# Two layers written out, with own orders of the first and the last stage, and the fourth sum ahead of the copy in every pair

### What is the reference?

```python
def rmsnorm(x, g):
    return x * rsqrt(mean(x * x) + EPS) * g
def half_ffn(x, g, w_gu, w_down):
    gate, up = split(rmsnorm(x, g) @ w_gu, 2)
    return x + 0.5 * ((silu(gate) * up) @ w_down)
for l in range(2):
    x = half_ffn(x, ffn1_norm[l], ffn1_w_gu[l], ffn1_w_down[l])
    x, state[l] = x + token_mix(rmsnorm(x, mix_norm[l]))   # three kinds of attention, caches
    x = half_ffn(x, ffn2_norm[l], ffn2_w_gu[l], ffn2_w_down[l])
y = rmsnorm(x, final_norm)
```

### What was edited?

- The loop over the two layers is written out on every engine; the gains of both layers are loaded once, at the start.
- The first stage of the first layer has an order of its own (`open_all`): x is loaded and split in natural order, 0 to 3 and then 4 to 7; the squares are made on ScalarE between the high parts and no longer ahead of the stage on GpSimd and VectorE; the weights of pair 1 go between the token sums; the parked product is in other banks and copied later; the product with ones comes one pair later.
- The first stage of the second layer takes the order of the second half's: product with ones right after the whole pair, square root and reciprocal early.
- The last phase of the last layer makes no split of x, no token sums and no weight blocks for a next layer. ScalarE squares each tile and scales it by the final gain, then starts a square root of a spare column; the outputs are then products of x and `rstd` alone, six on VectorE and two on GpSimd (before: five and three).
- In every pair ScalarE makes the high part of S4 before it copies the first product out of its bank (before: after it). In first phases S4 goes before S2.
- In the output projection, the squares of ScalarE come after the high parts of the token sums.

```diff
+def opens_all(l, p):
+    return l == 0 and p == 0
+
+
+def is_last(l, p):
+    return l == DEPTH - 1 and p == 2 * PHASES - 1
+
...
-def made_after(p, u):
-
+def made_after(p, u, last=False):
+
+    if last:
+        return [unit for unit in made_after(p, u) if unit[0] == "down"]
     if u <= 10:
...
-            order += [("up", p, 1, role) for role in ("A11", "S1", "A12", "S2", "S4")]
+            order += [("up", p, 1, role) for role in ("A11", "S1", "A12", "S4", "S2")]
...
+        FIRST_BANKS = (X_OF[0], Y_OF[0], Z_OF[0], 2 * SUM_PAIR)
 
...
             sp.dma_start(raw[0][:, :], w_stream[0]).then_inc(raw_loaded[0], 16)
-            for j in range(1, KD, 2):
-                sp.dma_start(x[:, ORDER[j], :], x_in[:, ORDER[j], :]).then_inc(x_loaded[ORDER[j]], 16)
-                if j == 3:
-                    sp.dma_start(raw[1][:, :], w_stream[1]).then_inc(raw_loaded[1], 16)
+            sp.dma_start(raw[1][:, :], w_stream[1]).then_inc(raw_loaded[1], 16)
+            for m in range(KD // 2, KD):
+                sp.dma_start(x[:, m, :], x_in[:, m, :]).then_inc(x_loaded[m], 16)
             for c in range(2, RAW):
                 sp.dma_start(raw[c][:, :], w_stream[c]).then_inc(raw_loaded[c], 16)
-            later_chunks = w_stream[RAW:STREAM].rearrange("(l c) p w -> l c p w", c=CHUNKS)
-            with sp.Fori(0, DEPTH) as l:
-                for c in range(CHUNKS):
+            for l in range(DEPTH):
+                for c in range(CHUNKS if l < DEPTH - 1 else CHUNKS - RAW):
                     sp.wait_ge(lo_split, nth(lo_split, l, LAST_OF[c] + 1))
-                    sp.dma_start(raw[c % RAW][:, :], later_chunks[l, c]).then_inc(raw_loaded[c % RAW], 16)
+                    sp.dma_start(raw[c % RAW][:, :], w_stream[l * CHUNKS + c + RAW]).then_inc(raw_loaded[c % RAW], 16)
...
@@ -753,6 +761,53 @@
                     act.wait_ge(sq_sum, nth(sq_sum, l, k * KD + j))
                 nc.scalar.activation(sq[:, :], x[:, m, :], ACT.Square).then_inc(sq_one, 1)
 
+            def first_square(j):
+
+                places = (sqacc[:, :], sq[:, :], early[:, 0, :], early[:, 1, :], gate[:, :], sq[:, :], early[:, 0, :], early[:, 1, :])
+                if j >= 5:
+                    act.wait_ge(sq_sum, j - 3)
+                nc.scalar.activation(places[j], x[:, j, :], ACT.Square).then_inc(sq_sum if j == 0 else sq_one, 1)
+
+            def open_all(l, p):
+
+                count_whole()
+                bulk_hi(l, 0, 0, t1_made, t1_hi_set)
+                make_hi(l, ("up", p, 1, "A11"))
+                make_hi(l, ("up", p, 1, "S1"))
+                for j in range(4):
+                    first_square(j)
+                bulk_hi(l, 0, 1, t2_made, t2_hi_set)
+                make_hi(l, ("up", p, 1, "A12"))
+                copy_s1(l, p, 1, 0, True)
+                make_hi(l, ("up", p, 1, "S4"))
+                make_hi(l, ("up", p, 1, "S2"))
+                copy_p5(l, p, 1, 0, True)
+                bulk_hi(l, 0, slice(2, 4), t4_made, t34_hi_set)
+                park(l, p, FIRST_BANKS)
+                make_hi(l, ("up", p, 1, "S3"))
+                make_hi(l, ("up", p, 2, "A11"))
+                for j in range(4, KD):
+                    first_square(j)
+                make_hi(l, ("up", p, 1, "A22"))
+                make_hi(l, ("up", p, 2, "A12"))
+                make_hi(l, ("up", p, 2, "S1"))
+                copy_u2(l, p, 1, 0)
+                make_hi(l, ("up", p, 2, "S2"))
+                copy_s1(l, p, 2, 0)
+                make_hi(l, ("up", p, 2, "S4"))
+                make_hi(l, ("up", p, 2, "S3"))
+                root(l, N_UP1)
+                copy_p5(l, p, 2, 0)
+                make_hi(l, ("up", p, 3, "A11"))
+                make_hi(l, ("up", p, 2, "A22"))
+                silu(l, p, 1, 0)
+                hidden_hi(l, p, 1, 0, tile_of(p, 1))
+                make_hi(l, ("up", p, 3, "A12"))
+                make_hi(l, ("up", p, 3, "S1"))
+                copy_u2(l, p, 2, 0)
+                make_hi(l, ("up", p, 3, "S2"))
+                up_cycle(l, p, 2)
+
             def bulk_hi(l, which, t, made, done):
 
...
@@ -764,13 +819,15 @@
                 act.wait_ge(made, nth(made, l, t_count(1, last)))
                 nc.scalar.activation(t_hi[:, t, first:last + 1, :], t_sum[:, t, first:last + 1, :], ACT.Copy).then_inc(done, last + 1 - first)
 
...
+            def park(l, p, whole_banks):
+
+                for role, half, banks_of in (("A12", 0, whole_banks[0:2]), ("A22", 1, whole_banks[2:4])):
                     act.wait_ge(chunk_used, nth(chunk_used, l, USED_AT[("up", p, 0, role)] + 1))
                     for i, bank in enumerate(banks_of):
                         done = nc.scalar.activation(parked[:, half, i * HALF:(i + 1) * HALF], banks[:, bank, 0:HALF], ACT.Copy)
                 done.then_inc(parked_read, 1)
+
+            def count_whole():
                 for s in (s1_copied, p5_copied, u2_copied, gate_silu, h_hi_set):
                     act.sem_inc(s, 1)
...
+                park(l, p, WHOLE_BANKS)
+                count_whole()
+                if not opens_all(l, p):
+                    root(l, N_UP2 if p else N_UP1)
                 copy_s1(l, p, 1, 0)
                 copy_p5(l, p, 1, 0)
                 make_hi(l, ("up", p, 1, "S3"))
@@ -794,8 +852,6 @@
                 make_hi(l, ("up", p, 2, "A12"))
                 make_hi(l, ("up", p, 2, "S1"))
                 copy_u2(l, p, 1, 0)
...
@@ -818,8 +874,8 @@
             def up_cycle(l, p, n, i=0, tile=None):
 
                 more = n + 2 < PAIR_N
+                make_hi(l, ("up", p, n + 1, "S4"), i)
                 copy_s1(l, p, n + 1, i)
-                make_hi(l, ("up", p, n + 1, "S4"), i)
                 make_hi(l, ("up", p, n + 1, "S3"), i)
                 silu(l, p, n, i)
                 copy_p5(l, p, n + 1, i)
...
                         act.wait_ge(result_read, nth(result_read, l, phase_job(p, j) + 1))
-                        gained_hi(ORDER[j], gains[:, g:g + 1])
+                        if is_last(l, p):
+                            square(l, N_UP2, j)
+                            m = ORDER[j]
+                            nc.scalar.activation(x[:, m, :], x[:, m, :], ACT.Copy, scale=gains[:, l, g:g + 1]).then_inc(y_gained, 1)
+                            if j == KD - 2:
+                                nc.scalar.activation(spare[:, :], epsb[:, :], ACT.Sqrt)
+                            continue
+                        gained_hi(ORDER[j], gains[:, l, g:g + 1])
                         square(l, N_UP2 if p >= PHASES else N_UP1, j)
                         if p >= PHASES:
                             if j % 2 == 0:
-                                token_sums_b(l, 0, j // 2, gains[:, g:g + 1], 1)
+                                token_sums_b(l, 0, j // 2, gains[:, l, g:g + 1], 1)
                             token_sums_hi(l, 0, j, 1)
 
             def ffn(l, which):
                 for p in range(PHASES * which, PHASES * which + PHASES):
-                    if opens(p):
+                    if opens_all(l, p):
+                        open_all(l, p)
+                    elif opens(p):
                         up_open(l, p)
                     else:
                         up_begin(l, p)
                         up_cycle(l, p, 0)
-                    with act.Fori(0, LOOP_TIMES) as i:
-                        for n in range(LOOP_FIRST, LOOP_FIRST + 2):
+                    with act.Fori(0, LOOP_TIMES - opens_all(l, p)) as i:
+                        for n in range(LOOP_FIRST + 2 * opens_all(l, p), LOOP_FIRST + 2 * opens_all(l, p) + 2):
                             up_cycle(l, p, n, i, bass.ds(i * 2 + tile_of(p, n), 1))
                     up_cycle(l, p, PAIR_N - 2)
                     if p == 1:
-                        act.wait_ge(gains_loaded, nth(gains_loaded, l, 16))
+                        act.wait_ge(gains_loaded, 16)
...
-            for j in range(0, KD, 2):
-                act.dma_start(x[:, ORDER[j], :], x_in[:, ORDER[j], :]).then_inc(x_loaded[ORDER[j]], 16)
+            for m in range(KD // 2):
+                act.dma_start(x[:, m, :], x_in[:, m, :]).then_inc(x_loaded[m], 16)
             act.dma_start(consts[:, :], consts_in).then_inc(const_loaded, 16)
+            act.dma_start(gains[:, :, :], gains_in.rearrange("l p g -> p l g")).then_inc(gains_loaded, 16)
             first = first_units(0)
             make_hi(0, first[0])
             act.wait_ge(gain_loaded, 16)
-            for m in ORDER:
+            for m in range(KD):
                 act.wait_ge(x_loaded[m], 16)
                 gained_hi(m, gain0[:, m:m + 1])
-                if m == KD // 2 + 1:
+                if m == KD // 2 - 1:
                     make_hi(0, first[1])
             make_hi(0, first[2])
             make_hi(0, first[3])
             for m in range(KD // 2):
                 nc.scalar.activation(b_first[:, m, :], x[:, m, :], ACT.Copy, scale=gain0[:, m:m + 1]).then_inc(b_set, 1)
```

(159 more changed lines are left out.)

42 lines of the change are left out of this document (17 added, 25 removed).

### Where does the old version spend its time?

The page is one execution under the profiler, slowest core; times in us unless marked ns, Lnnn a source line. Parts: engine busy times, 40 slices in busy tenths (PEclk is TensorE's granted clock), DMA queues, the critical chain, the costliest instruction groups (busy, mean ns, idle before and its releaser), DMA issues. The chain is left out here.

```text
span 2171.1 us, 46217 instructions
## 1 busy us (share of the span) xinstructions
PE 2050.0 (94%) x15802; PEld 1949.8 (90%) x15802; DVE 1515.3 (70%) x2603; ACT 1013.9 (47%) x2087; POOL 576.9 (27%) x485
## 2 busy tenths in 40 slices
PE   5899999999998999999989999999999989999995
PEld 5899999997678899999989999999966789999995
DVE  7883896453755986697778659854456588848967
ACT  5662453323644663354456425432255456525543
POOL 4320341211432330232133023212043233203402
PEclk8999999999999999999999999999999999999997
DMA  3233224432001224223322422435300103332342
GB/s 118 94 125 118 88 97 154 173 104 80 11 21 30 78 97 148 85 99 118 116 67 91 155 79 97 136 120 181 109 33 11 31 30 100 133 117 79 101 146 86
DMA packets 59491, 209.24 MB, mean 96 GB/s; under 512 B 6888, under 2 KB 8808, under 8 KB 58792
## 3 DMA queue, kind: packets, MB, share of 16 engines
q1 hardware_dynamic: 52416, 188.90, 26.7%
q10 hardware_dynamic: 6900, 18.10, 2.2%
HBM read 200.15 MB, written 7.41 MB: 96 GB/s over the span
## 5 line engine op out<-in xcount | busy, mean ns | idle before, releaser
L1166 DVE SCALAR_TENSOR_TENSOR w_lo<-raw,w_hi 128x512 fp32r<-128x512 f32 (+2 forms) x309 | 345.0, 1121 | 184.9 <-ACT w_hi L680 184.8
L680 ACT ACTIVATE w_hi<-raw 128x512 fp32r<-128x512 f32 (+2 forms) x309 | 224.2, 732 | 208.9 <-PE banks L1658 171.0
L1684 PE MATMUL banks<-xg_hi,w_hi 128*128 128x272 f32 x1008 | 294.3, 292 | 20.6 <-DVE w_lo L1166 13.4
L1684 PE MATMUL banks<-xg_hi,w_lo 128*128 128x272 f32 x1008 | 292.7, 290 | 0.0
L1684 PE MATMUL banks<-xg_lo,w_hi 128*128 128x272 f32 x1008 | 292.4, 290 | 0.0
L1086 POOL TENSOR_TENSOR w_sum<-raw 128x512 f32<-128x512 f32 x84 | 113.3, 1349 | 636.4 <-PE banks L1684 334.8
L1684 PE MATMUL banks<-t_hi,v_hi 128*128 128x272 f32 x672 | 200.5, 298 | 21.6 <-DVE up L1355 16.9
L1684 PEld LDWEIGHTS banks<-xg_hi,w_hi 128*128 128x128 f32 x1008 | 191.8, 190 | 23.0 <-DVE w_lo L1166 14.9
L1684 PE MATMUL banks<-t_hi,w_hi 128*128 128x272 f32 x672 | 195.8, 291 | 4.3 <-DVE w_lo L1166 4.3
L1684 PE MATMUL banks<-t_hi,w_lo 128*128 128x272 f32 x672 | 195.6, 291 | 0.0
L1684 PE MATMUL banks<-t_lo,w_hi 128*128 128x272 f32 x672 | 194.4, 289 | 0.0
(11 more groups left out here) (219 smaller groups left out, 5455.3 us busy)
## 6 DMA issues: line engine op xcount, KB each, us to landing
raw<-w_stream SPq DMA_DIRECT2D x356, 512.0 KB, 3.8
mla_quv<-w_mla ACTq DMA_DIRECT2D x2, 2048.0 KB, 10.3
bias<-bias_in ACTq DMA_DIRECT2D x2, 1698.5 KB, 6.8
x<-x_in SPq DMA_DIRECT2D x4, 272.0 KB, 7.0
x<-x_in ACTq DMA_DIRECT2D x4, 272.0 KB, 6.9
av_out<-vt ACTq DMA_DIRECT2D x2, 544.0 KB, 2.7
ak_out<-ak ACTq DMA_DIRECT2D x2, 544.0 KB, 4.0
ckv_out<-ckv ACTq DMA_DIRECT2D x2, 544.0 KB, 3.2
```

What stands on the lines that cost most here:

```text
L680: nc.scalar.activation(hi, from_, ACT.Copy).then_inc(hi_split, 1)
L1166: nc.vector.scalar_tensor_tensor(lo, from_, 1.0, hi.bitcast(f32), ALU.mult, ALU.subtract).then_inc(lo_split, 1)
L1684: done = mm(banks[:, bank, 0:HALF], w[:, wk], v[k], start=fresh and k == 0 and step == 0, stop=k == KD // 2 - 1 and step == 2, skip_group_ ...
```

### How long did it take before?

| what | value |
|---|---|
| median of 3 runs | 2172.54 us (2167.83 to 2175.21) |
| profiled execution | 2172.9 us, span 2171.1 us |
| TensorE busy (matmuls) | 2050.0 us, 94% |
| VectorE busy | 1515.3 us, 70% |
| ScalarE busy | 1013.9 us, 47% |
| GpSimd busy | 576.9 us, 27% |
| mean granted TensorE clock | 0.98 |

### Did it help?

Change in run time: -1.5%.

The changed kernel takes 2138.6 us (median of 4 runs, 2137.78 to 2138.96), the kernel before 2172.1 us on the same chip (2167.83 to 2175.21). The ratio is 0.9847, with a 95% interval of 0.9829 to 0.9864: faster by 1.5%, 33 us. The total lies where the prediction put it; most of its terms don't, and the rest of this document is about that.

The account below looks back on a forecast made before the run. The prediction took TensorE to bound the kernel, with gains only where it starves: 18 us (first stage) + 7 (second layer's first stage) + 9 (end) = 34 us, so 2138 us, range 2125 to 2152.

Parts of the forecast that it names:

- the loop's turn: Turn of the loop over layers, at the second layer's first stage: its gain was included in the 7 us taken there.
- a risk of 15 us for fetching code: Whole kernel: written-out layers make the engines wait some 15 us more for code, towards 2180 us; slower had chance 0.03.
- The order in the pairs: ScalarE's work in a pair, fourth sum's high part ahead of the first product's copy: should be worth nothing.
- The first stage: First layer's start: of 18 us behind the first tile 15 go, plus 3 us for half clock: 18 us.
- the way to a slower kernel that the prediction named: Some 40 pairs: first product's copy, 0.63 us later, holds up banks TensorE waits for, 25 us; slower had chance 0.03.
- The 3 us for the clock: First layer's first stage: 3 us for time at half clock that follows TensorE's gaps, part of the 18 us.
- The second layer's first stage: From 1100 us on, TensorE idle 5.7 of 40 us, clock of 0.91 costing 3.6 us more: 7 us to gain.
- The end: Kernel's end: unused token sums dropped, table loaded ahead, outputs shortened by ScalarE scaling before: 9 us to gain.
- its three pieces: Kernel's end: last tile ready about 3 us earlier, table load ahead some 2.5 us, outputs shrinking 2 to 4 us.

### Why the total was right and the parts were not

The change takes the kernel from 2172 to 2139 us. The forecast of 2138 us was met by luck: of its three terms two were far too large, and what filled the gap it had priced at nothing. The main cause is one that it didn't name, register arithmetic. Built up part by part, the medians were 2171.4 us before, 2158.3 with the layers written out, 2153.6 with the new order in the pairs as well, 2146.9 with the new last stage, 2147.7 with the second layer's new first stage, and 2138.6 with the whole change. The single steps of 5 to 7 us are read from medians whose intervals overlap, and each is borne out by the traces; the first and the last step are clear of the noise.

**The largest part, 13 us, is register arithmetic that writing out the layers removes.** With a loop over layers every count that a wait compares with depends on a loop counter, and each engine computes it in registers. With the layers written out and all else as it was, the kernel took 2158.3 us against 2171.4 (ratio 0.9939, interval 0.9916 to 0.9962), with 3064 register instructions in the trace and not 7315. With the layers written out but the counts still computed in registers it took 2169.2 us against 2172.4 (ratio 0.9988, interval 0.9973 to 1.0002), and TensorE's gap at the turn was gone there as well. So neither the turn nor the longer code is the cause, but the counts in registers are: the arithmetic, or the waits that compare with its result; no run parts these two. Written out on ScalarE, VectorE and GpSimd alone it gave 7.6 us by the medians; the other 5.4 us would belong to TensorE and SyncE, but the intervals overlap.

The traces of before and of the written-out kernel show where it ends. Of the 16.0 us between them TensorE's waits are 6.8 us: for VectorE's results of the output projection 8.2 us and then 7.3, for ScalarE's probabilities 8.0 in 12 waits and then 5.0 in 7, and the rest in smaller pieces. The other 9.6 us are in the busy time for the same 15802 matmuls (2050.0 and 2040.4 us, and 2050.2 with the counts kept in registers). An estimate of what the clock has in it: TensorE was busy at half clock for 53.8 us before, 41.7 written out and 57.6 with the registers kept, and half of the 12.1 us is 6 us. How it comes that fewer and shorter waits bring more clock was not tried, and these sums differ from trace to trace (48.6 us with the new order in the pairs added).

The Trainium skill, page "Advanced Engine Details and Errata", section "Sequencer Loop", says that the sequencer starts a control instruction in its microcode, and that other engine instructions can be read and queued while that runs. No trace here shows that queue; by the runs above not all of the arithmetic is hidden behind it.

**The step that failed: the written-out layers were priced at the turn alone.** The prediction counted only the loop's turn, inside its 7 us for the second layer, and even saw a risk of 15 us for fetching code. The gap at the turn, 1.70 us of issue ahead of the second layer's first product, went, and its time was waited instead for results of the last phase (2.8 us idle at the turn before, 3.0 us after). The page of before had a hint that the prediction passed over: in the chain that ended last, 9% of the span was "issue", time in which the engine waited for nothing that the profile shows. It is 9% with the counts kept in registers too, 1% with constants and 0% in the changed kernel. But it is a hint and no price: 9% of the span is 195 us, and 13 came of it; and with three engines written out it was 1% already, with 7.6 us of the 13 won.

**The order in the pairs was priced at nothing, and is worth about 5 us.** The reasoning was that TensorE is busy 149.44 of 150 us from 250 to 400 us. That stretch lies in a second phase, and the waits lie elsewhere. Over the whole span TensorE waited 20 times, 16.9 us in all, for VectorE's sum of the fifth product: four times in each of the four first phases, and once at the start of each second phase. Twelve of these waits, of 0.60 us each, stand in pairs in which ScalarE loads a function table of 1.28 us ahead of the copy; from 250 to 400 us it loads none. VectorE works in order, and ahead of the sum it makes the low part of S4, which needs ScalarE's high part, which stood behind the table load and the copy, which wait for TensorE. With the high part ahead of the copy the waits are 6.8 us in 7 in the changed kernel. With the old order put back alone, the changed kernel took 2143.5 us against 2138.6. The copy that now comes later holds up nothing (TensorE has no wait for it in either trace), so the way to a slower kernel that the prediction named didn't exist. Its price was also half of what its own working gives: 0.63 us in some 40 pairs were taken as 25 us, and the trace has 84 such copies, which would be 53 us.

**The first stage was priced at 18 us and gave about 6.** From the start to ScalarE's silu of the first parked pair, at 160 us, the whole change saves 8.1 us. Of these 2.1 were there already with the layers written out and the order in the pairs, the last stage and the second layer's stage changed; 5.9 belong to the stage's own order. Of 18 us of TensorE's waits behind the first tile 15 were to go. With the sum of the fifth product added, they were 21.0 us up to 130 us, and 15.3 were left. The waits for input tiles did go as predicted (13.6 us to the 8.5 before the first product). What was left out of the sum is VectorE, which has to make the low parts, the token sums and the input's splits, and it is now busy 13.89 of the 14 us from 31 us on. TensorE still waits 11.0 us for low parts of weights, where it was 9.3. And moving the squares to ScalarE left their sums on GpSimd, beside that busy VectorE: a low part of 0.68 us takes 1.81 us there. With GpSimd's seven sums left out (the first norm then has one tile's squares only) that silu came 5.7 us earlier. The Trainium skill, page "Advanced Engine Details and Errata", section "VectorE Performance Modes", has a note that VectorE's second SBUF port is shared with GpSimd, so that GpSimd's instructions and VectorE's two-port ones block each other. Whether these are two-port ones no trace shows; that the two engines hinder each other the trace confirms, with 5.9 us for three low parts beside GpSimd and 2.5 us for the same three without it. The 3 us for the clock aren't the stage's: the mean granted clock of the first 160 us went from 0.95 to 0.97, and was 0.97 already with the old first stage and all other steps.

**The second layer's first stage was priced at 7 us and gave 3 in its own stretch, nothing in the total.** The stretch from the first layer's second parked pair to the second layer's first is 378.3 us with the new form and 381.2 without. The same step puts S4 ahead of S2 in all first stages, and the stretches through the attention to the second halves' first stages got 2.1 and 2.4 us longer. Together the kernel took 2147.7 us against 2146.9.

**The end was priced at 9 us and gave 7.** With the new last stage the kernel took 6.8 us less, and in the traces 7.4 us lie behind the silu of the last parked pair. The mechanism was right, but its three pieces were all mis-sized, in both directions; here they are with what the traces of before and of the whole change show. Without the token sums the last square was to be over 3 us earlier, and it is 5.1 (7.3 us behind TensorE's last down product, and now 2.2). The table loaded ahead was to bring 2.5 us, and from the last square to the reciprocal it is 1.1 us less (5.5 and 4.4); the load itself took 1.28 us, and 1.1 of them stood between the product with ones and the square root. The outputs were to shrink by 2 to 4 us, and from the reciprocal to VectorE's last output it is 0.7 us less (10.5 and 9.8), since VectorE now makes six plain products in 6.17 us where it made five scaled ones in 6.88.

So the forecast of 18 + 7 + 9 = 34 us came out as the sum of other parts: by the medians 13 for the registers, 5 for the pairs, 7 for the end, -1 for the second layer's stage, and 9 for the last step. That step holds the first stage's own order, with 6 us in that stage, and, not tried by themselves, the later place of the squares in the output projection and the gains loaded once. A forecast of any part but the end would have missed.

### What carries over to other kernels?

When a loop counter enters the counts that waits compare with, look for a share of "issue" in the chain that ended last, and try the outer loop written out if the code is small enough; the share says that there is something and not how much. A stretch in which an engine is busy nearly all the time says nothing about stretches of another form, even inside the same kind of loop: sum the waits by what released them over the whole span, see when they fall, and follow the releaser's own order of work back. Before pricing a stage by TensorE's idle time alone, add up what VectorE has to do in it, and count its operations beside GpSimd at their slower time.

### What did the runs show of the hardware?

- With 7315 register instructions brought down to 3064 (and 808 semaphore instructions more), the kernel took 13 us less of 2171, spread over all stages, although TensorE was busy 94% of the time.
- Making a low part, a 128x512 float32 difference of two tiles in SBUF, takes VectorE 0.68 us alone and 1.81 us while GpSimd adds two SBUF tiles.
- ScalarE's table load takes 1.28 us and the next instruction starts 1.29 to 1.30 us after it did (2153.92 and 2155.22, ahead of the last square root). Before there are 44 loads in the trace, and 32 of them stand ahead of a copy or a silu in the first phases' pairs; the changed kernel has 35. Whether an order without them would be faster wasn't tried.
- The distance between two pairs in the loop of a second phase was 10.50 us in the written-out kernel and in the one with the pair order, and 10.56 or 10.57 before, with the new last stage, and in the whole change, although the pairs' code is the same in these last steps as in the second. Some 30 pairs at 0.06 us are 2 us. What causes it stays open; it wasn't tried.
- TensorE's granted clock fell to half, 1.2 of 2.4 GHz, in or behind long gaps of the first stage: it was 0.58 on the mean from 31 to 45 us before, when TensorE had been idle 7.8 us, and 0.97 in the same 14 us of the changed kernel, which has it behind its own gap of 5.8 us instead, with 0.80 from 45 to 60 us.
